# Two attention stages of a two-layer decoder step: order of transposes, copies and exponentials at their start, and place of the sample tokens' key work

**Profile.** One profiled execution on the slowest core, in us unless ns is written; L12 is line 12 of the kernel. 1 busy time (PEld: TensorE's weight loads), 2 busy tenths in 40 slices (PEclk: granted clock), 3 DMA queues, 4 the chain that ended last, 5 costly groups with the idle time before them and its releaser, 6 DMA issues. The chain is left out here.

```text
span 2274.0 us, 42713 instructions
## 1 busy us (share of the span) xinstructions
PE 2212.0 (97%) x17156; PEld 2019.8 (89%) x17156; DVE 1056.2 (46%) x1793; ACT 766.9 (34%) x1252; POOL 326.6 (14%) x411
## 2 busy tenths in 40 slices
PE   8999999999799999999999999999998999999999
PEld 8999999778455799999999999999666599999998
DVE  5433443444577454424444433444375844433442
ACT  4221222344565332212223222222254633222222
POOL 0000003102355120000020000003174420000002
PEclk9999999999999999999999999999999999999999
DMA  4332332434240223323332332332213023332332
GB/s 132 92 105 81 92 94 82 123 112 126 110 121 1 75 87 89 101 85 92 98 87 84 92 99 87 89 103 72 75 53 117 1 75 93 92 102 75 91 101 76
DMA packets 328217, 202.57 MB, mean 89 GB/s; under 512 B 11666, under 2 KB 308042, under 8 KB 328058
## 3 DMA queue, kind: packets, MB, share of 16 engines
q1 hardware_dynamic: 328122, 201.29, 29.9%
HBM read 194.74 MB, written 10.70 MB: 90 GB/s over the span
## 5 line engine op out<-in xcount | busy, mean ns | idle before, releaser
L161 DVE TENSOR_TENSOR w_lo<-w_stage,w_hi 128x1024 fp32r<-128x1024 f32 (+1 forms) x268 | 358.5, 1338 | 811.5 <-ACT w_hi L154 811.3
L154 ACT ACTIVATE w_hi<-w_stage 128x1024 fp32r<-128x1024 f32 (+1 forms) x278 | 314.1, 1130 | 724.8 <-PE y_ps L168 338.1
L166 PE MATMUL gate_ps<-h_hi,w_hi 128*128 128x260 f32 x1408 | 399.6, 284 | 8.0 <-DVE h_lo L190 4.4
L167 PE MATMUL gate_ps<-h_lo,w_hi 128*128 128x260 f32 x1408 | 398.7, 283 | 0.0
L166 PE MATMUL up_ps<-h_hi,w_hi 128*128 128x260 f32 x1408 | 398.1, 283 | 0.0
L166 PE MATMUL y_ps<-a_hi,w_hi 128*128 128x260 f32 x1408 | 398.0, 283 | 0.0
L167 PE MATMUL up_ps<-h_lo,w_hi 128*128 128x260 f32 x1408 | 397.9, 283 | 0.0
L168 PE MATMUL gate_ps<-h_hi,w_lo 128*128 128x260 f32 x1408 | 397.6, 282 | 0.0
L167 PE MATMUL y_ps<-a_lo,w_hi 128*128 128x260 f32 x1408 | 397.5, 282 | 0.0
L168 PE MATMUL y_ps<-a_hi,w_lo 128*128 128x260 f32 x1408 | 397.5, 282 | 0.0
L168 PE MATMUL up_ps<-h_hi,w_lo 128*128 128x260 f32 x1408 | 396.9, 282 | 0.0
(11 more groups left out here) (464 smaller groups left out, 3058.0 us busy)
## 6 DMA issues: line engine op xcount, KB each, us to landing
w_stage<-w_ffn_in SPq DMA_DIRECT2D x176, 512.0 KB, 3.7
w_stage<-w_ffn_out SPq DMA_DIRECT2D x64, 704.0 KB, 4.5
w_stage<-w_nsa_in SPq DMA_DIRECT2D x20, 512.0 KB, 3.6
w_stage<-w_dsa_in SPq DMA_DIRECT2D x16, 512.0 KB, 3.6
nsa_cmp_pages<-cache_nsa_cmp SPq DMA_DIRECT2D x16, 256.0 KB, 3.4
w_stage<-w_nsa_out SPq DMA_DIRECT2D x8, 512.0 KB, 3.7
w_stage<-w_dsa_out SPq DMA_DIRECT2D x8, 512.0 KB, 3.9
nsa_win_s<-state_nsa_win SPq DMA_DIRECT2D x1, 4080.0 KB
```

The costliest lines, as they stand in the source:

```text
L154: act.activation(e.w_hi[slot][:, 0:cols], e.w_stage[slot][:, 0:cols], ACT.Copy).then_inc(e.hi_done, 1)
L161: dve.tensor_tensor(e.w_lo[slot][:, 0:cols], e.w_stage[slot][:, 0:cols], e.w_hi[slot][:, 0:cols].bitcast(F32), ALU.subtract).then_inc(e.lo ...
L166: pe.matmul(out, w_hi, x_hi, start=first, stop=False)
L167: pe.matmul(out, w_hi, x_lo, start=False, stop=False)
```

**Old kernel.**

| | before |
|---|---|
| median of three runs | 2280.9 us |
| the profiled execution, its own time | 2275.85 us |
| span of the profiled execution | 2274.0 us |
| TensorE busy | 2212.0 us (97%) |
| VectorE, ScalarE, GpSimd busy | 1056.2, 766.9, 326.6 us |
| mean granted TensorE clock | 0.994 |

**Reference program.**

```
def dsa_project(h, w_in, pos):
    z = h @ w_in
    q = rope(z[..., :Q_DIM]...)
    kv = z[..., Q_DIM:Q_DIM + 2 * KV_DIM].reshape(b, t, 2, N_KV, HEAD_DIM)
    kv = jnp.stack([rope(kv[:, :, 0], pos), kv[:, :, 1]], axis=2)
    ...
def dsa_attend(q, qi, wi, qpos, ki, topk, gather_kv):
    ...                                   # indexer scores, top_k -> which keys count
    s = jnp.einsum('btkgd,btmkd->btkgm', q, k) * HEAD_DIM ** -0.5
    p = masked_softmax(s, valid[:, :, None, None, :])
    return jnp.einsum('btkgm,btmkd->btkgd', p, v)
```

**Patch.** In NSA the nine jobs are moved: job `n - 1` goes to step `n`, TensorE makes it behind the step's transposes of weights, ScalarE copies it ahead of the step's exponentials, and VectorE's spread of the sample columns is done in step 0 in place of step 1. In DSA the sample tokens' keys (an addition, four rotation operations, two transposes, one copy) and the five stores of keys and values leave the front and go into the attention (`LateKeys`). Two of ScalarE's four copies of values go to VectorE. The 64 warm-up matmuls ahead of the first scores become 20, put behind the scores of step 2.

```diff
 class Opening:
     JOBS, FIRST = 9, 3
-    AT = {2: (0,), 3: (1,), 4: (2,), 5: (3,), 6: (4, 5), 7: (6,), 8: (7,), 9: (8,)}
...
+class LateKeys:
+    def rotate(self, pool, part):
+        rows = low_row_of(self.z, 1024)
...
+        if part == 0:
+            pool.tensor_tensor(rows, rows, self.z_low[:, :], ALU.add).then_inc(self.added.sem, 1)
+            self.chain = Chain(pool, self.rotated)
+        if part == 1:
+            self.added.wait(pool, 1)
+            rope_products(self.chain, pool, *rope_args)
+        if part == 2:
+            rope_sums(self.chain, pool, *rope_args)
+    def turn(self, pe, bank):
+        self.rotated.wait(pe, 4)
+        for c in range(2):
+            m = pe.transpose(bank[:, c * TS:(c + 1) * TS], self.z[0:TS, NT - 1, 1024 + c * P:1024 + (c + 1) * P], self.e.ident[0:TS, 0:TS])
+        m.then_inc(self.turned.sem, 1)
+    def copy(self, act, bank):
+        self.turned.wait(act, 1)
+        act.activation(self.kt[:, :, TP:T], bank[:, 0:2 * TS]..., ACT.Copy).then_inc(self.copied.sem, 1)
+    def store(self, sp):
...
+        for t in range(4):
+            sp.dma_start(kv[:, t, :], z[:, t, 1024:1536]).then_inc(e.stored, 16)
+        self.rotated.wait(sp, 4)
+        sp.dma_start(e.dsa_kv_s[0]..., z[0:TS, 4, 1024:1536]).then_inc(e.stored, 16)
...
 def attention(...):                                       # GpSimd
             for m in range(M):
+                if late is not None and 4 <= m < 7:
+                    late.rotate(pool, m - 4)
...                                                        # TensorE
-            if opening is None:
-                warm_up(e, pe, o_ps[0][:, 0:P], 64)
-            else:
+            if opening is not None:
                 opening.first_turns(pe)
             scores(0)
             scores(1)
...
                     scores(n + 2)
-                if opening is not None and n in opening.AT:
-                    opening.job(pe, opening.AT[n][0])
+                if opening is None and n == 0:
+                    warm_up(e, pe, o_ps[0][:, 0:P], 20)
+                if late is not None and n == 6:
+                    late.turn(pe, o_ps[1])
                 if n >= 1:
                     for m in tiles_of(n - 1):
                         turn(m)
+                if opening is not None and 1 <= n <= opening.JOBS:
+                    opening.job(pe, n - 1)
...
-                if opening is not None and n in opening.AT:
-                    for k in opening.AT[n][1:]:
-                        opening.job(pe, k)
...                                                        # ScalarE
+                if opening is not None and 1 <= n <= opening.JOBS:
+                    opening.job_copy(act, n - 1)
                 if n + 2 < N:
                     for m in tiles_of(n + 2):
                         exp(m)
-                if opening is not None and n in opening.AT:
-                    for k in opening.AT[n]:
-                        opening.job_copy(act, k)
...                                                        # VectorE
+                if n == 0 and opening is not None:
+                    opening.spread(dve)
...
-                if n == 1 and opening is not None:
-                    opening.spread(dve)
...
 def dsa_front(...):                                       # SyncE
-            k_rot.wait(sp, 8)
-            k_rot_dve.wait(sp, 4)
-            z_act.wait(sp, evacuated(NT - 1, 3) + 4)
-            for t in range(4):
-                sp.dma_start(kv[:, t, :], z[:, t, 1024:1536]).then_inc(e.stored, 16)
-            sp.dma_start(e.dsa_kv_s[0]..., z[0:TS, 4, 1024:1536]).then_inc(e.stored, 16)
...                                                        # GpSimd
-            low(3)
-            low_added.wait(pool, 4)
-            rope_sample(chain, pool, 1024, KV, p_cos, p_sin)
...                                                        # TensorE
-            k_rot.wait(pe, 8)
-            for c in range(2):
-                m = pe.transpose(pair_ps[:, 1, c * TS:(c + 1) * TS], ...)
...                                                        # ScalarE
-            for t in (2, 0, 1, 3):
-                evacuate_values(t)
+            for t in (2, 0):
+                act.activation(z[:, t, 1280:1536], banks[t][:, 256:512], ACT.Copy, scale=e.rs_col[:, t:t + 1])
             k_turned.wait(act, 1)
             act.activation(kt[:, 0, 0:TP], x0[:, :], ACT.Copy)
-            k_turned.wait(act, 3)
-            act.activation(kt[:, :, TP:T], pair_ps[:, 1, 0:2 * TS]..., ACT.Copy)
...                                                        # VectorE
+            for t in (1, 3):
+                dve.tensor_scalar(z[:, t, 1280:1536], banks[t][:, 256:512], e.rs_col[:, t:t + 1], None, ALU.mult)
             k_turned.wait(dve, 2)
             dve.tensor_copy(kt[:, 1, 0:TP], pair_ps[:, 0, :])
```

More of the change, by code:

```diff
@@ L1172, in copy_job, with __init__ @@
     return copy(dst[:, TP:T], sample_ps[:, 0:TS], scale)
+class LateKeys:
+    def __init__(self, e, z, z_low, kt):
+        self.e, self.z, self.z_low, self.kt = e, z, z_low, kt
+        self.added, self.rotated, self.turned, self.copied = e.sig(
+            "df_low_added", "df_k_rotated", "df_k_turned", "df_turn_read_act")
+        self.chain = None
+    def rotate(self, pool, part):
+        e = self.e
+        rows = low_row_of(self.z, 1024)
+        rope_args = (self.z[0:TS, 4:5, 1024:1024 + KV * HD], KV, e.cos[0:TS, 4:5, :], e.sin[0:TS, 4:5, :],
+                     e.rms[:, 0:KV * 16], e.rs[:, 0:KV * 16])
+        if part == 0:
[13 more added lines that the diff above has]
+        self.turned.wait(act, 1)
+        act.activation(self.kt[:, :, TP:T], bank[:, 0:2 * TS].rearrange("p (c b) -> p c b", b=TS), ACT.Copy).then_inc(self.copied.sem, 1)
+    def store(self, sp):
+        e, z = self.e, self.z
+        kv = e.dsa_kv_p[0, 0].rearrange("(t p) c k d -> p t (c k d)", p=P)
+        for t in range(4):
+            sp.dma_start(kv[:, t, :], z[:, t, 1024:1536]).then_inc(e.stored, 16)
+        self.rotated.wait(sp, 4)
+        sp.dma_start(e.dsa_kv_s[0].rearrange("b s c k d -> (b s) (c k d)"), z[0:TS, 4, 1024:1536]).then_inc(e.stored, 16)
+        e.stores += 5
 class Branch:
@@ L1179, in __init__, with attention @@
         self.kt, self.v_of, self.bias, self.gate = kt, v_of, bias, gate
-def attention(e, name, qt, branches, compressed, ot, prefetch, aside=None, prepare=None, opening=None):
+def attention(e, name, qt, branches, compressed, ot, prefetch, aside=None, prepare=None, opening=None, late=None):
     nc = e.nc
@@ L1368, in _ @@
                             compressed_values(s - 1)
+                        if late is not None and s == 2:
+                            late.copied.wait(pe, 1)
                         values(s - 1, 0)
@@ L1420, in _ @@
                         exp(m)
-                if opening is not None and n in opening.AT:
-                    for k in opening.AT[n]:
-                        opening.job_copy(act, k)
+                if late is not None and n == 6:
+                    late.copy(act, o_ps[1])
                 if j == 2 and s >= 2 and (s - 1) % nb == 0:
@@ L2344, in low_row_of, with dsa_front @@
     return z[0:TS, NT - 1, col:col + 512]
-def dsa_front(e, z, qt, kt, bias, s_s, spare):
+def dsa_front(e, z, z_low, qt, kt, bias, s_s, spare):
     nc = e.nc
@@ L2375, in sb @@
             return ctx.enter_context(nc.sbuf_tensor(f"dsa_{n}", shape, dt))
-        z_low = sb("z_low", [TS, 512])
         qi_t, ki_t, wi = spare[:, 0:4, :], sb("ki_t", [P, 1, T]), sb("wi", [P, NT, N_IDX])
@@ L2422, in _ @@
             sp.dma_start(e.dsa_idx_s[0].rearrange("b s d -> (b s) d"), z[0:TS, 4, 2048:2112]).then_inc(e.stored, 16)
-            k_rot.wait(sp, 8)
-            k_rot_dve.wait(sp, 4)
-            z_act.wait(sp, evacuated(NT - 1, 3) + 4)
-            kv = e.dsa_kv_p[0, 0].rearrange("(t p) c k d -> p t (c k d)", p=P)
-            for t in range(4):
-                sp.dma_start(kv[:, t, :], z[:, t, 1024:1536]).then_inc(e.stored, 16)
-            sp.dma_start(e.dsa_kv_s[0].rearrange("b s c k d -> (b s) (c k d)"), z[0:TS, 4, 1024:1536]).then_inc(e.stored, 16)
-            e.stores += 7
+            e.stores += 2
         @block.gpsimd
@@ L2692, in _ @@
                 m.then_inc(k_turned.sem, 1)
-            k_rot.wait(pe, 8)
-            for c in range(2):
-                m = pe.transpose(pair_ps[:, 1, c * TS:(c + 1) * TS], z[0:TS, NT - 1, 1024 + c * P:1024 + (c + 1) * P], e.ident[0:TS, 0:TS])
-            m.then_inc(k_turned.sem, 1)
         def out_of(g, t, rows):
@@ L2729, in evacuate_keys @@
                 act.activation(z[:, t, 1024:1280], banks[t][:, 0:256], ACT.Copy, scale=e.rs_col[:, t:t + 1]).then_inc(z_act.sem, 1)
-            def evacuate_values(t):
-                act.activation(z[:, t, 1280:1536], banks[t][:, 256:512], ACT.Copy, scale=e.rs_col[:, t:t + 1]).then_inc(z_act.sem, 1)
             def copy(job, dst, src, scale):
@@ L2818, in _ @@
             evacuate(3, 4)
```

(22 more changed lines are left out.)

**Forecast.** The prediction took TensorE to bound the kernel. Its terms, 11 us in the first mixer and 6.2 us in the second, about 17 us, led from 2280.9 to 2263.5 us, with a range of 2256 to 2271 us.

**Effect.** Faster: a run takes 1.0% less time than it did.

The change makes the kernel faster: 2256.68 us (median of four runs, 2252.97 to 2257.99) against 2280.61 us for the kernel before on the same chip (four runs, 2277.08 to 2282.07). The ratio is 0.9896, with a 95% interval of 0.9882 to 0.9910. That is 23.9 us less; 2263.5 us was forecast, with a range of 2256 to 2271 us.

The account below looks back on a forecast made before the run.

Parts of the forecast that it names:

- 6.2 us in the second: Second mixer (DSA), front and attention's start: 3.2 us plus 6.5 us gained, less 3.5 us, makes 6.2 us.
- The ring: First mixer (NSA): job copies wait behind exponentials, these for maxima, these for transposes made after the job; cutting it: 11 us.
- the first mixer's term: First mixer (NSA), nine jobs sharing one bank: 11 us gained from TensorE's waits; some of the spread's wait may stay.
- three waits of 12.5 us together: First mixer (NSA): TensorE waits 6.3 + 4.0 us for ScalarE's copies and 2.2 us for VectorE's spread.
- 3.2 us from an earlier end of the front: Second mixer (DSA): without the sample keys and stores, the block ends some 3.2 us earlier.
- 6.5 us from the warm-up ahead of the scores: Second mixer (DSA): first scores start without the warm-up between 1737.12 and 1743.63, gaining 6.5 us.
- 3.5 us given back: Second mixer (DSA): scores and first transposes run at clock 0.50, giving back an estimated 3.5 us.
- going into slack: Second mixer (DSA): GpSimd's rotation and the small transposes go into slack; no time was charged for them.
- The rival of the forecast: Second mixer attention: clock stays half some 20 us, costing about 10 us; kernel about 2286 us; slower by over 0.2%: 0.03.
- its other half: First mixer's opening: ScalarE waits for TensorE's job ahead of its exponentials, delaying each step as much as the bank wait did.

**Why the prediction was right, and where its sizes were off.**

The direction, the place and the mechanism were right; the time came out 6.8 us below the forecast of 2263.5 us, only 0.7 us inside the lower end of the range. (The forecast's own terms, 11 us in the first mixer and 6.2 us in the second, give 2280.9 - 17.2 = 2263.7 us.) The main cause of the gain is the first mixer's attention: its stage fell from 158.13 to 141.24 us, 16.9 of the 22.9 us between the two profiled spans, because TensorE no longer stands idle there for the copy of one job before it makes the next: 11.6 us of waits for copies and 2.2 us for the spread are gone, and its idle time fell from 14.4 to 0.9 us. With the first mixer's part of the change alone the kernel took 2261.79 us against 2279.78 us.

- The ring. The forecast said that TensorE waits for ScalarE's copy of the job before, the copy waits behind exponentials, those wait for VectorE's maxima, and these for transposes that TensorE makes only after the job. That held: with both orders changed no such wait is left. Which of the two places closes the ring was not asked in the forecast. With the copies ahead of the exponentials alone the kernel took 2264.84 us and TensorE idled 2.9 us of the 60 us from 580 to 640 us, none of it for a copy of a job: 2.2 us went to the spread and 0.7 us to the first copies. With the jobs behind the transposes alone it took 2269.85 us and idled 6.6 us, 4.8 us of it for copies. With neither it idled 14.4 us, with both and the spread a step earlier 0.9 us. So the place of the copies behind the exponentials is what closes the ring. What the jobs' new place adds to it is not shown: what remains of TensorE's idle time when the copies alone are moved goes with the spread.
- The size of the first mixer's term was the step that failed: 11 us were counted where 16.9 us were measured. They were counted from three waits of 12.5 us together, less something for the spread. The spread's wait of 2.2 us went wholly, because the spread, done a step earlier, now ends before it is needed; a fourth wait on the same ring (1.3 us, TensorE's compressed values waiting for the last job's copy) was left out of the sum. The idle time that went is 14.4 - 0.9 = 13.5 us.
- The other part that was missed is the clock. In the kernel before TensorE's clock fell from 2.4 to 1.2 GHz twice at the end of idle gaps of 2.2 and 2.7 us (0.50 from 590 to 592 us and from 600 to 603 us), and the useful work in these spells took longer. After the change the clock stays at 1.00 through the stage. That is put at the remaining 16.9 - 13.5 = 3.4 us. The forecast charged the lower clock to the second mixer but gave no credit for it in the first. That the two spells follow from the gaps is read from the traces, and not every gap did it: behind one of 3.0 us, up to 614.96 us, the clock stayed at 1.00. No run held the clock while keeping the gaps.
- The second mixer. Forecast: 3.2 us from an earlier end of the front, 6.5 us from the warm-up ahead of the scores, 3.5 us given back. Measured: the block starts 3.5 us sooner behind the projection, the first scores 10.0 us sooner, and 3.7 us are given back; 6.3 us in all against 6.2 us. The sum is right, but partly by luck, for the reason given for the give-back was half wrong. It was put down to the half clock alone, with the sample keys' rotation and transposes going into slack. With 64 warm-up matmuls put back and the clock full when the scores started, 2.15 us were still lost: GpSimd's rotation delays the scaling that the transposes wait for (one wait is 1.25 us, 0.31 us before), and TensorE waits 0.9 us for the copy of the sample keys, which ScalarE does behind exponentials, the same pattern that the change removes in the first mixer. The half clock, with the 20 warm-up matmuls that the forecast put at nothing, costs 1.6 us and not 3.5 us. Nor was the warm-up's 6.5 us a fixed price: with the front shortened and the 64 matmuls put back they took 3.73 us, since the clock had not fallen there.
- The rival of the forecast, that the clock stays at half for some 20 us of the second mixer, did not come: it was back some 3 us behind the first scores. Nor did its other half, that ScalarE would now wait for TensorE's jobs and delay each step by as much: TensorE idled 0.9 us of the 60 us.

**What to carry to other kernels.**

When two in-order engines pass one buffer back and forth, look for the ring: put the consumer's read ahead of its own waits, and the producer's next fill behind the work that the other engines wait for. Here the read's place alone took away every wait for a copy, the fill's place alone left 4.8 us of them, and with both moved and the side work done a step earlier the last 2.2 us of waits went too. When idle gaps in a TensorE-bound stretch close, count the work that ran at the lower clock beside them as a gain of its own, a quarter of the idle time here (3.4 against 13.5 us). Work that is moved out of a stage's tail into the next stage is not free even where its engine has slack: if the path engine waits for what stands behind it in the list, its length comes back, 2.15 us here.

**What the hardware showed that was not expected.**

The same idle gap ahead of the first mixer's attention (1.43 us just before its first transposes in all six traces) let the clock fall in some executions and not in others: from 580 to 585 us it was 1.00 in the kernels before and after and with the first mixer's part alone, but 0.65 with the copies alone ahead, 0.69 with the jobs alone behind, and 0.66 with the second mixer's warm-up put back, though none of these edits touches what stands ahead of the stage. The 64 warm-up matmuls took 6.59, 6.45, 5.23, 5.16 and 3.73 us in the five traces that have them, the shortest where the clock never fell; that one stands behind an idle gap of 1.03 us, the others behind 2.51 to 2.61 us. So one and the same stage can differ by a microsecond or more from one execution to the next: with the same instructions and the same 0.9 us of idle time the first mixer's stage took 141.24 us with the whole change and 142.53 us with the second mixer's warm-up put back. The Trainium skill, in the page "TensorE: Matmul & The Clock Gate", section "What's actually happening", says that the moment at which the clock rises under load varies from run to run. The 5.16 to 6.59 us of the four warm-ups that began at half clock agree.
